# Weight pieces of a decoder layer, stored as two blocks of 4 KB rows and loaded by one transfer each

### What does this kernel compute?

```python
h = rmsnorm(x, ln_mix)
hq, hf, hi, hg, mq, mk, mv, ga, gb = jnp.split(h @ w_in, IN_OFFSETS, axis=-1)
z = sigmoid(ga) * (hgrn2(hq, hf, hi, hg) @ w_up_a) + sigmoid(gb) * (moba(mq, mk, mv) @ w_up_b)
x = x + z @ w_out
h = rmsnorm(x, ln_cross)
x = x + cross_attn(h, rmsnorm(mem, ln_mem), wq_x, wk_x, wv_x, wo_x)
h = rmsnorm(x, ln_ffn)
# peer: 8 heads, 16 experts of 16,384 for each token and head
q = (h @ w_query).reshape(T, 8, 2, 128)
e_idx, w = top16(q, sub_keys)                 # product keys
act = gelu(einsum('td,thkd->thk', h, expert_u[e_idx]))
x = x + einsum('thk,thkd->td', w * act, expert_v[e_idx])
out = rmsnorm(x, ln_final)
```

### What does the change do?

In DRAM a weight piece becomes two blocks of 128 rows of 4 KB. The first block has columns 0 to 1,023 of every partition's row, the second columns 1,024 to 2,047. One transfer still loads a piece, and takes for each partition a row of each block, so SBUF holds what it held before. The sub-keys, the other inputs and the gathers are as they were.

```diff
                 else:
-                    sp.dma_start(ring[:, n % SLOTS], weights[n]).then_inc(w_here[n % SLOTS], 16)
+                    sp.dma_start(ring[:, n % SLOTS].rearrange("p (h d) -> p h d", h=2), weights[n].rearrange("h p d -> p h d")).then_inc(w_here[n % SLOTS], 16)
...
-    weights = np.concatenate([laid[n] for n, _, _ in STREAM], axis=1).reshape(P, PIECES, SLOT).transpose(1, 0, 2)
+    weights = np.concatenate([laid[n] for n, _, _ in STREAM], axis=1).reshape(P, PIECES, 2, D).transpose(1, 2, 0, 3)
```

### Where does the old version spend its time?

How to read it: one execution, slowest core, us unless ns; L and a number is a source line. 1 busy time by engine, 2 the same in 40 slices (tenths; PEclk the granted TensorE clock), 3 DMA queues, 4 the chain that set the end, 5 groups by cost and what they waited for, 6 DMA issues and landing times.

```text
span 291.8 us, 3897 instructions; the slowest of 8 cores (288.7 to 291.8 us)
## 1 busy us (share of the span) xinstructions
PE 185.2 (63%) x1616; PEld 98.7 (34%) x1616; DVE 114.7 (39%) x274; ACT 41.9 (14%) x111; POOL 47.7 (16%) x55
## 2 busy tenths in 40 slices
PE   1499999499999968567687468530562423323334
PEld 0388887254564534103573216110110000000001
DVE  1900689125043131001110007578965454345362
ACT  2200313010126111010101011102110000000003
POOL 2441010000000000000000002771474434400000
PEclk9999999859999999755889757655555555555557
DMA  7999999999999999999999999999999999999980
GB/s 170 308 348 300 357 335 334 337 345 352 344 314 330 338 343 348 329 331 347 337 350 334 333 325 321 334 336 349 336 318 341 347 350 339 349 317 340 342 284 24
DMA packets 14165, 94.21 MB, mean 323 GB/s; under 512 B 1775, under 2 KB 2168, under 8 KB 3268
## 3 DMA queue, kind: packets, MB, share of 16 engines
q1 hardware_dynamic: 8784, 60.00, 61.5%
q0 software_dynamic: 5216, 33.89, 34.3%
q10 hardware_dynamic: 148, 0.08, 0.1%
HBM read 93.76 MB, written 0.20 MB: 322 GB/s over the span
## 4 chain that ended last, share of the span: by engine, by line
DMA 58%; PE 24%; SPq 6%; DVE 6%; issue 3%; ACT 1%; POOL 1%; DVEq 0%
DMA ring<-in_weights 24%; DMA ring<-in_experts,arena 23%; PE bank L314 20%; DMA ring<-in_subkeys 12%; SPq L244 5%; PE bank L564 1%; POOL ring L281 1%; DVE arena L942 1%; SPq L247 1%; DVE arena L875 1%; PE bank L418 1%; PE bank L507 1%; PE bank L466 1%; DVE arena L872 1%; ACT arena L605 0%
## 5 line engine op out<-in xcount | busy, mean ns | idle before, releaser
L314 PE MATMUL bank<-ring,arena 128*32 128x256 f32 (+3 forms) x704 | 68.7, 418 | 13.0 <-DMA ring<-in_weights 7.9
L564 PE MATMUL bank<-ring,arena 128*32 128x256 f32 x256 | 34.5, 634 | 60.7 <-DVE arena L936 60.7
L281 POOL DMA_INDIRECT ring<-in_experts,arena x34 | 37.8, 1113 | 171.9 <-DVE arena L919 137.6
L942 DVE SCALAR_TENSOR_TENSOR arena<-ring,arena 128x1024 f32<-128x1024 f32 x32 | 39.2, 1226 | 36.4 <-DMA ring<-in_experts,arena 36.2
L314 PEld LDWEIGHTS bank<-ring,arena 128*32 128x32 f32 (+1 forms) x704 | 32.8, 127 | 44.4 <-issue 23.4
L564 PEld LDWEIGHTS bank<-ring,arena 128*32 128x32 f32 x256 | 6.5, 141 | 88.5 <-DVE arena L936 88.5
L314 PE MATMUL bank<-arena,ring 128*128 128x256 f32 x128 | 31.1, 408 | 3.9 <-DMA ring<-in_weights 3.9
L314 PEld LDWEIGHTS bank<-arena,ring 128*128 128x128 f32 x128 | 26.3, 207 | 9.1 <-issue 5.0
L314 PE MATMUL bank<-ring,xg 128*32 128x256 f32 x192 | 16.8, 487 | 10.7 <-DMA ring<-in_weights 10.7
L711 ACT ACTIVATE arena<-arena 128x1 f32<-128x1 f32 x32 | 6.5, 203 | 74.5 <-DVE arena L942 74.5
L314 PEld LDWEIGHTS bank<-ring,xg 128*32 128x32 f32 x192 | 6.2, 130 | 19.1 <-DMA ring<-in_weights 14.6
(11 more groups left out here) (177 smaller groups left out, 153.3 us busy)
## 6 DMA issues: line engine op xcount, KB each, us to landing
ring<-in_weights SPq DMA_DIRECT2D x54, 1024.0 KB, 32.7
x_sb<-in_xT SPq DMA_DIRECT2D x2, 512.0 KB, 5.9
mem_sb<-in_mem SPq DMA_DIRECT2D x1, 1024.0 KB, 36.4
ring<-in_subkeys SPq DMA_DIRECT2D x2, 512.0 KB, 32.7
ring<-in_experts,arena POOLq DMA_INDIRECT x34, 31.8
arena<-past_rows POOLq DMA_DIRECT2D x4, 56.0 KB, 7.7
out<-arena SPq DMA_DIRECT2D x1, 128.0 KB, 1.7
pack<-in_packed SPq DMA_DIRECT2D x1, 93.5 KB, 2.6
```

The costliest lines, as they stand in the source:

```text
L281: pool.indirect_dma_start(dst, None, table, bass.IndirectOffsetOnAxis(ap=index.bitcast(u32), axis=0)).then_inc(here, 16)
L314: return nc.tensor.matmul(o, lhsT, rhs, start=start, stop=stop)
L564: last = nc.tensor.matmul(y[j * OWN:(j + 1) * OWN, 0:T].rearrange("p (b c) -> p b c", c=P), l["cd"][:, n % 4, :], v[:, j], start=False, st ...
L942: STT(out=l["junk"], in0=ring[:, slot(n), 0:D], scalar=1.0, in1=l["H"], op0=ALU.mult, op1=ALU.mult, accum_out=l["dots"][:, n:n + 1]).then_ ...
```

### What were the times without the change?

| | |
|---|---|
| time, median of 3 runs | 295.4 us (294.79 to 297.19) |
| profiled execution: span of the slowest core | 291.8 us (cores 288.7 to 291.8) |
| busy: PE / DVE / ACT / POOL | 185.2 / 114.7 / 41.9 / 47.7 us |
| granted TensorE clock, median of die 0 / die 1 | 0.742 / 0.731 |
| DMA packets, bytes | 14,165, 94.21 MB |
| weight loads | 54 of 1,024 KB, 32.7 us from issue to landing |
| gathers | 34, 31.8 us from issue to landing |

### Did it help?

The edit cost 1.6% of the run time.

The changed kernel takes 300.22 us (median of 4 runs, 299.46 to 301.5); beside it the kernel before took 295.6 us (4 runs). The ratio is 1.0157, with a 95% interval of 1.0121 to 1.0192. It is slower, by 4.6 us.

The account below looks back on a forecast made before the run. The prediction took the path of transfers to bound the kernel; the 6,912 added runs would hide under a limit on bytes, a sum of 0 us, at most 1 to 2 us either way. It expected 295.2 us, range 290.5 to 301.5.

Parts of the forecast that it names:

- the transfers as the bound: Whole kernel: the path of transfers bounds it, DMA engines busy 0.99 to 1.01 from 20 to 260 us, at 329 to 344 GB/s.
- a limit on bytes behind the DMA engines: Weight and gather queues: 20.9 and 21.2 GB/s per engine look like a byte limit, under which shorter runs hide.
- the sum is 0 us: Weight loads: 6,912 more runs, 432 on each engine, hide and cost 0 us, at most 1 to 2 us either way.
- The rival it named: DMA engines set the rate: each added run costs 20 ns, 432 of them 8.6 us, time 304 us; chance 0.27.
- The way to faster: Weight stages: shorter reads lift 329 to 344 GB/s to the better figure, some 2% of 170 us, 292 us; chance 0.25.
- The second effects: Last weights beside gathers: some 4 us later, second selection slips 4 us, a dozen gathers queued, transfers without a gap.

### Why was the prediction wrong?

**The main cause.** Each run of a transfer (one contiguous row that an engine copies) costs the DMA engine some 9 ns besides its bytes. The commonest packet of a weight load takes 309 ns for 8 KB and 159 ns for 4 KB, so a row of 8 KB cut in two costs 318 ns. The change adds 54 x 128 = 6,912 runs, 432 on each of 16 engines, and 432 x 9 ns = 3.9 us. The kernel became 4.6 us slower (295.6 to 300.22 us, ratio 1.0157, 1.0121 to 1.0192) and 3.6 us in a second sitting, on a chip where the kernel before took 300.41 us (1.0134, 1.0091 to 1.0176); there the mean span of the eight cores grew by 3.9 us. With runs of 2 KB, three times as many added, it lost 11.7 us, which is 9.0 ns a run.

**What bounds the kernel.** The prediction had the transfers as the bound, and that held. The DMA engines are busy for 0.99 to 1.01 of the weight stages before and after, and the instructions of TensorE and VectorE are untouched. In the two profiles the mean span of the cores grew by 5.3 us: 2.8 us of it is longer packet time of the weights, 2.2 us is idle time of the engines, most of it at the handover from weights to gathers. With the two runs of a partition side by side the packet time grew by 3.9 us, with runs of 2 KB by 11.8 us. So the price of the runs is the larger part of the loss, and in the profiled execution of the change it is not all.

**The step that failed.** The prediction put the price of the added runs at nothing and forecast 295.2 us. It read a limit on bytes behind the DMA engines from two facts: the weights' queue and the gathers' queue run at one rate (20.9 and 21.2 GB/s per engine), and the rate is flat whatever the compute engines do. Under such a limit shorter runs would hide, "the sum is 0 us". Neither fact bears on it. Both queues send mostly rows of 8 KB through the same 16 engines, so a price of a run is in both rates alike; and a flat rate fits a limit in the engines as well as one behind them. The packets themselves would have told: 60 to 64% of those of 8 KB, by core, take exactly 309 ns, close to the shortest of all (307 ns), and the mean is 384.8 because the others take longer. What those wait for the trace does not tell, but it does not hide the added runs: the mean for 8 KB went from 384.8 to 2 x 195.3 = 390.6 ns with the change, to 393.6 ns with the two runs side by side and to 412.0 ns with four runs. With the engines full, the added runs lengthen the line.

The range of 290.5 to 301.5 us does hold the 300.22 us, but only by the room it left for the rival below; the forecast of no change did not come true.

The Trainium skill, DMA: Bandwidth & Descriptors, section Why small descriptors are slow (HBM only), states a fixed overhead of about 3 cycles for each packet, with 32 bytes moved in a cycle. The runs agree that it is fixed, the same for 2, 4 and 8 KB, but not on its size: 8 KB are 256 such cycles and take 300 ns, so 3 cycles would be 3.5 ns, an estimate from the Trainium skill's figures, where 9 ns are measured.

**The rival it named.** "Each added run has a price of its own" was the prediction's strongest way to slower, with 20 ns assumed and 304 us from it. The mechanism was right and the size is 9 ns: 3.9 us on 295.6 make 299.5 us. It should have carried the forecast and not a chance of 0.27.

**The way to faster** was that shorter reads would lift the rate. It fell: from 43.85 to 43.11 MB in the same 130 us.

**The second effects.** The prediction had the last weights come some 4 us later and the transfers "go on without a gap", since a dozen gathers would be queued. (It dated the landing of the last sub-keys at 190.22 us; by its row they landed at 156.29 + 33.84 = 190.13 us, and 190.22 is when TensorE starts.) There was a gap, and it came before the first gather, which was issued between 182.4 and 187.4 us on the eight cores and before the change between 178.3 and 180.6 us. On core 0 the engines were busy for 0.26 of the time between 185 and 190 us, 3.7 us lost, and that core had the longest span (299.0 us; core 2, without a hole, 291.9). Three cores had such a hole, and they had the three longest spans; the kernel before had none in its profile (0.85 to 1.02 on every core). The 4 KB runs at that place do not make it: it was there (0.37) with the change made only in the first 42 pieces, the last 12 weight pieces having their 8 KB rows. It was there too (0.58 and 0.74 on two cores) with 8 KB rows throughout and at most 8 pieces in flight, so a shorter stock in the queue may be what opens it; that kernel took no more time than before (ratio 1.000, 0.9971 to 1.0029). With the change made only in the first 42 pieces the kernel lost 1.0%; only in the last 12, in the second sitting, it lost 0.3%, and the whole change lost 1.3% there: 4 KB runs were no dearer at the handover than elsewhere, though the loss of the last 12 is a small one (0.08 to 0.57%).

**The other suspects.** The queue holds fewer bytes with the change (23.9 us from issue to landing for 32.7). By itself that did not lower the rate or cost time within 0.3%: it is the run with 8 pieces in flight just named, whose loads took 25.4 us. The distance of 512 KB between the blocks does not lower the rate: with the two runs of a partition side by side, 256 bytes apart, 42.85 MB came in the 130 us where the changed kernel had 43.11.

**What stays open.** With the runs side by side the kernel took 1.0088 of before (1.0061 to 1.0115), with the blocks 1.0157 and 1.0134. Some 1 to 2 us of the slowest core may belong to the place of the blocks, or to how deep the hole happens to be there; the interval of 1.0088 lies just below that of 1.0157 and overlaps that of 1.0134, and the runs do not tell. As a mean of the eight cores the loss was 3.4 us side by side and 3.9 us with the blocks in the second sitting, and the two agree within the scatter, so most of that difference is in the slowest cores alone. Why the hole is deep on some cores and absent on others, and whether the shorter stock is its cause, was not tried.

### What carries over to other kernels?

When the DMA engines are full (share near 1.00), count runs as well as bytes: here one more run on each engine cost about 9 ns, and 4 KB rows took 1.3 to 1.6% longer and 2 KB rows 4.0% longer than 8 KB rows, in a kernel that streams 60 MB this way. Two queues at one rate are no evidence of a limit on bytes while their rows have one length; compare the commonest length of packets of two sizes before deciding what hides. Keep the contiguous row of a partition as long as the slot allows.

### What did the runs show of the hardware?

- A packet's commonest length was linear in its size to the nanosecond: 84, 159 and 309 ns for 2, 4 and 8 KB, which is 9 ns and 75 ns for each 2 KB.
- The queue ahead of the engines held fewer bytes when its runs were short: a weight load took 32.7, 23.9 and 17.9 us from issue to landing with 8, 4 and 2 KB runs, while the engines stayed full. A short queue alone, with 8 KB runs and 25.4 us, cost no time (ratio 1.000, 0.9971 to 1.0029).
- One chip moved 33.20 MB where another moved 33.80 in the same 100 us with 8 KB runs (means of eight cores), and its kernel before took 300.41 us for 296.32. The step from 8 to 4 KB was 1.8 and 2.0%.
